# One conditioning slab in four of the lead: from a VectorE row sum to sixteen TensorE products

## The chip, the cores and the metric

The kernel runs on one core of one Trainium2 chip. The metric is the device time of one execution in microseconds. Four compute engines matter here: TensorE (PE; its weight loads are listed apart as PEld), VectorE (DVE), ScalarE (ACT) and, for a few constants, GpSimd (POOL). SyncE (SP) issues nearly all the transfers. Each engine works through its own instructions in order, and semaphores tie them together.

## The reference, cut to what matters

A two-layer decoder trunk over 256 tokens of width 2048. Every sublayer first scales and shifts its input with numbers made from a conditioning vector:

```python
cs = jax.nn.silu(c)
for l in range(DEPTH):
    mod = (cs @ ada_w[l] + ada_b[l])[:, None, :]
    sh_a, sc_a, g_a, sh_m, sc_m, g_m = jnp.split(mod, N_MOD, axis=-1)
    h = x * (1.0 + sc_a) + sh_a
    if l < N_A_LAYERS:
        y = gla_mixer(h, gla_w_in[l], ...)      # first step: h @ w_in
```

What the change touches is the very first of these: `sc_a` and `sh_a` of layer 0 (2048 numbers each), and the first products `h @ w_in` that need them.

## The kernel before, in words

Weights stream in from HBM once. A weight tile is 128 x 1024 numbers (0.5 MB) and goes through a ring of four slots: ScalarE rounds it to `w_hi` (line 380), VectorE makes the rest `w_lo = raw - w_hi` (line 767), and TensorE multiplies three products of halves (lines 1175, 1176 and 1179; twelve matmuls with 512 moving columns for a tile). The activations `h` are split into `h_hi` and `h_lo` in the same way.

The conditioning numbers come from "slabs". A slab is 128 output numbers x 2048 inputs (1 MB); before the change VectorE multiplies it by the row `cs`, spread over all partitions, and adds up along the row in one instruction (line 772, `accum_out` into a column of `mod_t`). `mod_done` counts the slabs.

The **lead** is the first stage. It has eight *pairs* (`pr` = 0 to 7). A pair is two groups of 128 features, and it needs four slabs: two of the scale, two of the shift. With them VectorE makes the coefficients `coef` of the pair (lines 956 and 957), ScalarE applies them to the turned input `xT` (line 539) and rounds to `h_hi` (line 542), VectorE makes `h_lo` (line 938), and TensorE then does a narrow product for the gates (line 1348) and the three weight tiles of the pair.

VectorE runs this one pair ahead, in *rounds*. Round `pr` (the loop at line 945) is: first slab of pair `pr`; `h_lo` of pair `pr-1`; then, in turn, a weight tile of pair `pr-1` and a slab of pair `pr`, until three tiles and four slabs are done; then the coefficients of pair `pr`. So the first slab of a round stands ahead of `h_lo`, and everything on TensorE for a pair follows that `h_lo`.

SP issues, for each pair, four slabs and then three tiles (lines 280 to 288). Slabs have eight buffers, so those of a pair reuse the buffers of the pair two before. A tile's load waits until VectorE has split the tile four before it (`lo_ready`, line 245); the slabs of the next pair are queued behind those loads.

After the lead come the rest of the layer and the second layer, a long stream of tiles with slabs of later sublayers in between.

Of the kernel before, what the change touches and what calls it, by code (L numbers as in the profile page):

```python
# [7 lines left out]
P = 128  # L8
D = 2048
SEQ = 256  # L10
TOK = SEQ // P
KT = D // P
# [36 lines left out]
LEAD, LEAD_BUFS = 2 * KT, 8  # L49
LEAD_MODS = 4  # L50
LEAD_TILES = 3

MOD_AT = {10: (1, 2, 4, 5, 7, 8, 10, 12, 13, 15), 8: tuple(range(1, 16, 2)), 6: (1, 4, 6, 9, 12, 14), 4: (1, 5, 9, 13), 2: (2, 8), 0: ()}

# [18 lines left out]
PAIRS = KT // 2  # L73
# [26 lines left out]
def build_kernel(nc, tiles, mods, c_t, x_rows, mod_b, ln_t, b1_t, bg_t, w_gl, wgu, normg_t, ln_rows, b2_rows, out):  # L100
    F32, F32R, BF16 = mybir.dt.float32, mybir.dt.float32r, mybir.dt.bfloat16
    ACT, ALU = mybir.ActivationFunctionType, mybir.AluOpType
    ctx = ExitStack()
    with ctx:
# [3 lines left out]
        def sem(name):  # L108
            return ctx.enter_context(nc.semaphore(name))
# [21 lines left out]
        mod_t = sb("mod_t", [P, N_MODT])  # L131
        mod_bt = sb("mod_bt", [P, N_MODT])
# [4 lines left out]
        coef = sb("coef", [P, 4, KT])  # L137
        coef2 = sb("coef2", [P, 4, KT])
        c_col = sb("c_col", [P, 2, KT])
# [6 lines left out]
        ps = ctx.enter_context(nc.psum_tensor("ps", [P, 8, 512], F32))  # L146
# [37 lines left out]
        lead_loaded = [sem(f"lead_loaded{i}") for i in range(LEAD_BUFS)]  # L184
        consts_made, sc_cleared = sem("consts_made"), sem("sc_cleared")
        c_diag, c_spread, diag_made = sem("c_diag"), sem("c_spread"), sem("diag_made")
        mod_b_loaded, gl_loaded = sem("mod_b_loaded"), sem("gl_loaded")
        xt_copied, lead_coef, gl_done = sem("xt_copied"), sem("lead_coef"), sem("gl_done")
        hi_ready, lo_ready, tile_used, mod_done = sem("hi_ready"), sem("lo_ready"), sem("tile_used"), sem("mod_done")
        c_ln, c_log, c_sig, cs_ready = sem("c_ln"), sem("c_log"), sem("c_sig"), sem("cs_ready")  # L190
        coef_ready, xn_ready, x_updated = sem("coef_ready"), sem("xn_ready"), sem("x_updated")
# [46 lines left out]
        @block.sync  # L238
        def _(sp):
            sp.dma_start(c_col[:, 0, :], c_t).then_inc(c_loaded, 16)  # L240
            sp.dma_start(mod_bt[:], mod_b).then_inc(mod_b_loaded, 16)

            def load_tile(t, slot, first=False, skipped=0):
                if not first:
                    sp.wait_ge(lo_ready, t - skipped - RING + 1)
                sp.dma_start(raw[:, slot, :], tiles[bass.ds(t, 1), :, :].rearrange("a p n -> p (a n)"))\
                  .then_inc(raw_loaded[slot], 16)

            def load_mod(a, slot, first=False):
                if not first:  # L250
                    sp.wait_ge(mod_done, a - 1)
                sp.dma_start(mod_w[:, slot, :], mods[bass.ds(a, 1), :, :].rearrange("a p n -> p (a n)"))\
                  .then_inc(mod_loaded[slot], 16)

            EARLY_FREE = [(h_turned, PAIRS * (H_GLAO + 1)), (src_lo, 56), (head_lo, SB_H // 2)]

            def load_early(e, j):
                if j == 0:
                    sp.wait_ge(*EARLY_FREE[e])
                sp.dma_start(early_raw[:, j, :], tiles[EARLY_AT[e] + j, :, :]).then_inc(early_loaded[j], 16)  # L260

            def body(t, a, per_body, at=None, n=BODY, skipped=0, early=False, ahead=None):
                at = at or mod_positions(per_body)
                for j in range(n):
                    if not early or j >= EARLY:
                        load_tile(t + j, j % RING, skipped=skipped)
                    if ahead is not None and j in EARLY_LOAD:
                        load_early(ahead, EARLY_LOAD.index(j))
                    if j in at:
                        load_mod(a + at[j], at[j] % 2)  # L270

            def load_lead(a):
                buf = a % LEAD_BUFS
                if a >= LEAD_BUFS:
                    sp.wait_ge(mod_done, a - LEAD_BUFS + 1)
                elif buf == LEAD_BUFS - 1:
                    sp.wait_ge(cs_ready, 1)
                sp.dma_start(lead_bufs[buf], mods[a, :, :]).then_inc(lead_loaded[buf], 16)

            for pr in range(PAIRS):  # L280
                for i in range(LEAD_MODS):
                    load_lead(LEAD_MODS * pr + i)
                    if pr == 0 and i == 0:
                        sp.dma_start(X[:], x_rows).then_inc(x_loaded, 16)
                        sp.dma_start(gl_w, w_gl).then_inc(gl_loaded, 16)
                for i in range(LEAD_TILES):
                    t = LEAD_TILES * pr + i
                    load_tile(t, t % RING, first=t < RING)
            body(T0["gq1"], LEAD, None, HALF_AT, HALF_BODY)
            for name, off, bodies, per in SCHEDULE:  # L290
                t = T0[name] + off
                if bodies == 1:
                    body(t, PLAN[t][0], per, skipped=early_before(t), early=t in EARLY_AT,
                         ahead=EARLY_AT.index(t + BODY) if t + BODY in EARLY_AT else None)
                    continue
                with sp.Fori(0, bodies) as b:
                    body(t + BODY * b, PLAN[t][0] + per * b, per, skipped=early_before(t))
            for half in range(2):
                for tok in range(TOK):
                    cols = slice(half * TW, (half + 1) * TW)  # L300
                    sp.wait_ge(x_updated, 3 + TOK * half + tok + 1)
                    sp.dma_start(out[tok * P:(tok + 1) * P, cols], X[:, tok, cols]).then_inc(out_stored, 16)
            sp.wait_ge(out_stored, 16 * 2 * TOK)
# [449 lines left out]
        def _(dve):  # L753
# [189 lines left out]


            for pr in range(PAIRS + 1):
                for i in range(LEAD_MODS):
                    if pr < PAIRS:
                        lead_mod(LEAD_MODS * pr + i)
                    if pr and i == 0:
                        lead_h(pr - 1)  # L950
                    if pr and i < LEAD_TILES:
                        lead_tile(LEAD_TILES * (pr - 1) + i)
                if pr < PAIRS:
                    a, kts = LEAD_MODS * pr, slice(2 * pr, 2 * pr + 2)
                    dve.wait_ge(mod_done, LEAD_MODS * (pr + 1))
                    nc.vector.scalar_tensor_tensor(coef[:, 0, kts], mod_t[:, a:a + 2], 1.0, mod_bt[:, a:a + 2], ALU.add, ALU.add)
                    nc.vector.tensor_tensor(coef[:, 1, kts], mod_t[:, a + 2:a + 4], mod_bt[:, a + 2:a + 4], ALU.add).then_inc(lead_coef, 1)  # L957

            g3 = lambda v: v.rearrange("p (j t) -> p j t", j=GJ)
            chunks = lambda v: v.rearrange("p (c t) -> p c t", t=CHUNK)  # L960
# [209 lines left out]
        def _(pe):  # L1170
# [12 lines left out]
            def stripe_tile(t, j, par, inputs=None, slot=None, bank=None):  # L1183
                pe.wait_ge(hi_ready, t - skipped[0] + 1)
                if inputs is not None:
                    pe.wait_ge(h_lo_ready, inputs)
                slot = j % RING if slot is None else slot
                bank = 2 * par if bank is None else bank
                parts = [(2 * (j % ST) + i, tok, slice(i * SW, (i + 1) * SW)) for i in range(2) for tok in range(TOK)]
                for kt, tok, c in parts:  # L1190
                    times_hi(ps[:, bank + tok, :], kt, tok, slot, c, kt == 0, more=True)
                pe.wait_ge(lo_ready, t - skipped[0] + 1)
                for kt, tok, c in parts:
                    last = times_lo(ps[:, bank + tok, :], kt, tok, slot, c, kt == KT - 1, more=True)
                last.then_inc(tile_used, 1)
# [143 lines left out]
            for pr in range(PAIRS):  # L1339
                turn_pair(H_GLA, pr, X)  # L1340

            pe.wait_ge(xt_copied, PAIRS)
            pe.wait_ge(gl_loaded, 16)
            for pr in range(PAIRS):
                pe.wait_ge(h_lo_ready, pr + 1)
                for kt in (2 * pr, 2 * pr + 1):
                    c = slice(kt * RANK, (kt + 1) * RANK)
                    last = mm(ps[0:RANK, 6, 0:SEQ], gl_w[:, c], xT[:, kt, :], start=kt == 0, stop=kt == KT - 1)  # L1348
                if pr == PAIRS - 1:
                    last.then_inc(gl_done, 1)  # L1350
                for i, bank in enumerate((2, 0, 4)):
                    t = LEAD_TILES * pr + i
                    stripe_tile(t, pr, None, slot=t % RING, bank=bank)

            def gates():
                pe.wait_ge(gl_copied, 1)
# [194 lines left out]
def _cols(v):  # L1551

    return v.reshape(-1, P).T
# [6 lines left out]
def _layout(x, c, ada_w, ada_b, ln_g, ln_b, gla_w_in, gla_w_gate_up, gla_b_gate, gla_norm_g, gla_w_out, kv_ada_w,  # L1560
# [9 lines left out]
    at = {"sh_a": 0, "sc_a": 1, "g_a": 2, "sh_m": 3, "sc_m": 4, "g_m": 5}  # L1570

    wa, ba = ada_w[0][:, :2 * D].T.reshape(2, PAIRS, 2, P, D)[::-1], ada_b[0][:2 * D].reshape(2, PAIRS, 2, P)[::-1]
    mods, mod_b = [wa.transpose(1, 0, 2, 3, 4).reshape(LEAD, P, D)], [_cols(ba.transpose(1, 0, 2, 3).reshape(-1))]
    for name in MODS[2:]:
        if name in ("sh_k", "sc_k"):
            w, b, i = kv_ada_w, kv_ada_b, int(name == "sc_k")
# [31 lines left out]
```

## Time and profile before

| what | value |
|---|---|
| runs of the kernel before, median (lowest to highest) | 2327.47 us (2323.48 to 2329.54) |
| the profiled execution, its time | 2329.34 us |
| its span in the trace, first to last instruction | 2327.6 us |
| TensorE busy in the span | 2252.4 us, 97% |
| VectorE busy | 1750.9 us, 75% |
| ScalarE busy | 1131.2 us, 49% |
| mean granted TensorE clock | 0.986 of full |

Busy time of TensorE is modelled from instructions that overlap, so 97% says that TensorE almost always had something in flight, not that it ran at its peak. A granted clock of 1.00 is 2.4 GHz and 0.50 is 1.2 GHz. Times of rows are microseconds from the start of the span.

### The profile page before, as it was taken

How to read it: one execution, taken by the hardware profiler on the slowest of the kernel's cores; microseconds unless marked ns; L12 is line 12 of the kernel's file. 1: busy time of each engine (PE TensorE's matmuls, PEld its weight loads, DVE VectorE, ACT ScalarE, POOL GpSimd, SP SyncE). 2: the span in 40 equal slices, each digit the busy share in tenths (PEclk: the TensorE clock that was granted, in tenths of full speed). 3: DMA queues.
4: the chain of work that ended last, by engine and by line, in shares of the span. 5: the costliest groups of instructions: out<-in, count | busy, mean ns of one | idle time of the engine just before them, and what ended most of it. 6: DMA issues, size and time to landing. Idle time of an engine off the chain costs nothing.

```text
span 2327.6 us, 30609 instructions
## 1 busy us (share of the span) xinstructions
PE 2252.4 (97%) x10180; PEld 1846.6 (79%) x10180; DVE 1750.9 (75%) x1701; ACT 1131.2 (49%) x1389; POOL 18.6 (1%) x42
## 2 busy tenths in 40 slices
PE   5799999999999999999999989999999999999997
PEld 3578877778888888888878878887888888888886
DVE  6889679888888888898777986667666445556656
ACT  3354455464444454444555555545444445444442
POOL 1000000000000000000000000000000000000000
PEclk8899999999999999999999999999999999999999
DMA  9979889859999999869859876664777655766563
GB/s 389 393 292 367 327 318 379 305 194 367 363 371 371 370 363 366 335 249 357 287 201 350 325 280 236 236 222 133 274 279 276 206 182 180 234 191 195 193 227 125
DMA packets 146393, 658.13 MB, mean 283 GB/s; under 512 B 16528, under 2 KB 16848, under 8 KB 115712
## 3 DMA queue, kind: packets, MB, share of 16 engines
q1 hardware_dynamic: 144000, 642.05, 75.5%
q0 software_dynamic: 2304, 14.92, 1.7%
q8 instruction: 53, 0.87, 0.1%
q14 instruction: 36, 0.29, 0.0%
HBM read 654.77 MB, written 2.13 MB: 282 GB/s over the span
## 4 chain that ended last, share of the span: by engine, by line
PE 82%; DVE 7%; DMA 5%; issue 3%; ACT 2%; SPq 0%; DVEq 0%; ACTq 0%
PE ps L1175 26%; PE ps L1179 26%; PE ps L1176 26%; DMA raw<-in_tiles 2%; DMA R<-in_mods 2%; DVE mod_w L772 2%; DVE w_lo L767 2%; PE ps L1272 2%; DMA mod_w<-in_mods 1%; ACT w_hi L380 1%; PE ps L1370 0%; PE ps L1385 0%; DVE R L772 0%; DVE X L907 0%; DVE X L847 0%
## 5 line engine op out<-in xcount | busy, mean ns | idle before, releaser
L767 DVE TENSOR_TENSOR w_lo<-raw,w_hi 128x1024 fp32r<-128x1024 f32 x756 | 918.5, 1222 | 506.4 <-ACT w_hi L380 456.6
L1175 PE MATMUL ps<-w_hi,h_hi 128*128 128x512 f32 x3024 | 1195.7, 395 | 0.3 <-ACT w_hi L380 0.2
L380 ACT ACTIVATE w_hi<-raw 128x1024 fp32r<-128x1024 f32 x756 | 798.1, 1060 | 808.7 <-PE ps L1179 597.6
L1176 PE MATMUL ps<-w_hi,h_lo 128*128 128x512 f32 x3024 | 1185.0, 392 | 0.0
L1179 PE MATMUL ps<-w_lo,h_hi 128*128 128x512 f32 x3024 | 816.6, 390 | 2.1 <-DVE w_lo L767 2.0
L1175 PEld LDWEIGHTS ps<-w_hi,h_hi 128*128 128x128 f32 x3024 | 572.1, 189 | 125.7 <-issue 5.9
L1179 PEld LDWEIGHTS ps<-w_lo,h_hi 128*128 128x128 f32 x3024 | 569.3, 188 | 123.9 <-DVE w_lo L767 4.3
L1176 PEld LDWEIGHTS ps<-w_hi,h_lo 128*128 128x128 f32 x3024 | 572.4, 189 | 117.4 <-issue 1.0
L772 DVE SCALAR_TENSOR_TENSOR mod_w<-mod_w,cs 128x2048 f32<-128x2048 f32 x200 | 457.0, 2285 | 19.4 <-DMA mod_w<-in_mods 12.2
L1075 DVE TENSOR_TENSOR h_lo<-R,h_hi 128x512 fp32r<-128x512 f32 x128 | 87.6, 684 | 7.6 <-ACT h_hi L669 7.6
L426 ACT ACTIVATE S<-ps,b1t 128x256 f32<-128x256 f32 x128 | 50.3, 476 | 70.7 <-PE ps L1272 70.7
L669 ACT ACTIVATE h_hi<-R 128x512 fp32r (+1 forms) x128 | 78.8, 616 | 0.0
L413 ACT ACTIVATE S<-ps 128x1024 f32<-128x1024 f32 x41 | 42.2, 1028 | 59.6 <-PE ps L1179 59.2
L539 ACT ACTIVATE R<-R,coef 128x256 f32<-128x256 f32 x16 | 8.7, 594 | 78.2 <-DVE coef L957 78.2
L1348 PE MATMUL ps<-R 128*16 128x256 f32 x32 | 11.5, 496 | 35.5 <-DVE h_lo L938 35.5
L772 DVE SCALAR_TENSOR_TENSOR R<-R,cs 128x2048 f32<-128x2048 f32 x16 | 36.6, 2287 | 9.3 <-DMA R<-in_mods 9.3
L1272 PEld LDWEIGHTS ps<-ident,S 128*128 128x128 f32 x336 | 39.2, 140 | 5.5
L1272 PE MATMUL ps<-ident,S 128*128 128x128 f32 x336 | 43.5, 272 | 0.0
L1056 DVE TENSOR_TENSOR R<-S 128x1024 f32 (+1 forms) x32 | 39.0, 1219 | 0.0
L1348 PEld LDWEIGHTS ps<-R 128*16 128x16 f32 x32 | 2.9, 109 | 41.6 <-DVE h_lo L938 25.2
L907 DVE TENSOR_TENSOR X<-X,R 128x1024 f32<-128x1024 f32 x24 | 29.2, 1218 | 0.0
L846 DVE TENSOR_TENSOR S<-ps,G 128x1024 f32<-128x1024 f32 (+1 forms) x20 | 19.9, 995 | 10.0 <-PE ps L1179 9.8
(162 smaller groups left out, 725.2 us busy)
## 6 DMA issues: line engine op xcount, KB each, us to landing
raw<-in_tiles SPq DMA_DIRECT2D x756, 512.0 KB, 4.6
mod_w<-in_mods SPq DMA_DIRECT2D x200, 1024.0 KB, 7.2
R<-in_mods SPq DMA_DIRECT2D x16, 1024.0 KB, 10.4
R<-in_ln_rows POOLq DMA_DIRECT2D x8, 1024.0 KB, 8.6
R<-in_tiles SPq DMA_DIRECT2D x12, 512.0 KB, 5.4
G<-in_mods SPq DMA_DIRECT2D x4, 1024.0 KB, 11.7
S<-in_mods SPq DMA_DIRECT2D x4, 1024.0 KB, 13.7
G<-g_rows POOLq DMA_DIRECT2D x4, 1024.0 KB, 9.0
```

Of the source, the lines that this page charges most:

```text
L380: nc.scalar.activation(w_hi[:, slot, :], raw[:, slot, :], ACT.Copy).then_inc(hi_ready, 1)
L413: nc.scalar.activation(dst, ps[:, 2 * par:2 * par + 2, :], ACT.Copy).then_inc(rows_copied, 1)
L426: ins = nc.scalar.activation(turned_buf[:, blk * SEQ:(blk + 1) * SEQ], ps[:, 6 + blk // 2, (blk % 2) * SEQ:(blk % 2 + 1) * SEQ], ACT.Relu, ...
L669: nc.scalar.activation(h_hi[:, slot:slot + 2, :], R[:, bass.ds(kt * SEQ, 2 * SEQ)].rearrange("p (a t) -> p a t", a=2), ACT.Copy).then_inc( ...
L767: nc.vector.tensor_tensor(w_lo[:, slot, :], raw[:, slot, :], w_hi[:, slot, :].bitcast(F32), ALU.subtract)\
L772: nc.vector.scalar_tensor_tensor(buf, buf, 1.0, cs[:], ALU.mult, ALU.mult, accum_out=mod_t[:, bass.ds(a, 1)]).then_inc(mod_done, 1)
L1056: nc.vector.tensor_tensor(R[:, bass.ds(i * TW, TW)], turned_buf, turned_buf, ALU.mult).then_inc(squared, 1)
L1075: nc.vector.tensor_tensor(h_lo[:, slot:slot + 2, :], R[:, bass.ds(kt * SEQ, 2 * SEQ)].rearrange("p (a t) -> p a t", a=2), h_hi[:, slot:slo ...
L1175: mm(dst, h_hi[:, kt, toks], w_hi[:, slot, c], start=start, stop=False, skip_group_check=more)
L1176: return mm(dst, h_lo[:, kt, toks], w_hi[:, slot, c], start=False, stop=False, skip_group_check=more)
L1179: return mm(dst, h_hi[:, kt, tok * P:(tok + 1) * P], w_lo[:, slot, c], start=False, stop=stop, skip_group_check=more)
L1272: last = nc.tensor.transpose(ps[:, 6 + blk // 2, o:o + P], rows[:, tok * SW + blk * P:tok * SW + (blk + 1) * P], ident[:])
```

## The change

Of the four slabs of a pair, the last (index 3, the second half of the shift) is no longer summed by VectorE. On the host it is laid out the other way round, inputs on the partitions, and TensorE sums it with sixteen matmuls of a 128 x 128 stationary block and one moving column of `c_col`, into one column of PSUM bank 7. The size of the slab stays 1 MB. VectorE adds the bias from there. The slab is loaded first of its pair, and a slab's load waits for the whole pair whose buffers it reuses.

```diff
+LEAD_ORDER = (3, 0, 1, 2)
...
                 if a >= LEAD_BUFS:
-                    sp.wait_ge(mod_done, a - LEAD_BUFS + 1)
+                    sp.wait_ge(mod_done, LEAD_MODS * (a // LEAD_MODS - 1))
...
             for pr in range(PAIRS):
-                for i in range(LEAD_MODS):
+                for i in LEAD_ORDER:
                     load_lead(LEAD_MODS * pr + i)
...
             for pr in range(PAIRS + 1):
-                for i in range(LEAD_MODS):
+                for i in range(LEAD_MODS - 1):
                     if pr < PAIRS:
                         lead_mod(LEAD_MODS * pr + i)
                     if pr and i == 0:
                         lead_h(pr - 1)
-                    if pr and i < LEAD_TILES:
+                    if pr:
                         lead_tile(LEAD_TILES * (pr - 1) + i)
                 if pr < PAIRS:
...
-                    dve.wait_ge(mod_done, LEAD_MODS * (pr + 1))
...
+                    dve.wait_ge(mod_done, LEAD_MODS * pr + LEAD_MODS - 1)
+                    dve.wait_ge(lead_shift, pr + 1)
...
+                    nc.vector.tensor_tensor(coef[:, 1, kt + 1:kt + 2], ps[:, 7, pr:pr + 1], mod_bt[:, a + 3:a + 4], ALU.add).then_inc(lead_coef, 1)
...
+            def second_shift(pr):
+                a = LEAD_MODS * pr + LEAD_ORDER[0]
+                slab = lead_bufs[a % LEAD_BUFS]
+                pe.wait_ge(lead_loaded[a % LEAD_BUFS], 16 * (a // LEAD_BUFS + 1))
+                for kt in range(KT):
+                    last = mm(ps[:, 7, pr:pr + 1], slab[:, kt * P:(kt + 1) * P], c_col[:, 0, kt:kt + 1], start=kt == 0, stop=kt == KT - 1)
+                last.then_inc(lead_shift, 1)
...
             pe.wait_ge(xt_copied, PAIRS)
+            second_shift(0)
...
             for pr in range(PAIRS):
...
                 for i, bank in enumerate((2, 0, 4)):
                     t = LEAD_TILES * pr + i
                     stripe_tile(t, pr, None, slot=t % RING, bank=bank)
+                if pr + 1 < PAIRS:
+                    second_shift(pr + 1)
```

On VectorE, round 2 of the lead (mod_w, R: buffers of the slabs; mod_w,mod_t<-mod_w,cs is a slab's sum). Before:

```order
L772 SCALAR_TENSOR_TENSOR mod_w,mod_t<-mod_w,cs 128x2048 [waits lead_loaded0]
L938 TENSOR_TENSOR h_lo<-R,h_hi 128x512 [waits h_hi_ready]
L767 TENSOR_TENSOR w_lo<-raw,w_hi 128x1024 [waits hi_ready]
L772 SCALAR_TENSOR_TENSOR mod_w,mod_t<-mod_w,cs 128x2048 [waits lead_loaded1]
L767 TENSOR_TENSOR w_lo<-raw,w_hi 128x1024 [waits tile_used,hi_ready]
L772 SCALAR_TENSOR_TENSOR R,mod_t<-R,cs 128x2048 [waits lead_loaded2]
L767 TENSOR_TENSOR w_lo<-raw,w_hi 128x1024 [waits tile_used,hi_ready]
L772 SCALAR_TENSOR_TENSOR R,mod_t<-R,cs 128x2048 [waits lead_loaded3]
L956 SCALAR_TENSOR_TENSOR coef<-mod_t,mod_bt 128x2 [waits mod_done]
L957 TENSOR_TENSOR coef<-mod_t,mod_bt 128x2
```

The same round in the changed kernel (its line 774 is 772 of before, 940 is 938, 769 is 767):

```order
L774 SCALAR_TENSOR_TENSOR mod_w,mod_t<-mod_w,cs 128x2048 [waits lead_loaded0]
L940 TENSOR_TENSOR h_lo<-R,h_hi 128x512 [waits h_hi_ready]
L769 TENSOR_TENSOR w_lo<-raw,w_hi 128x1024 [waits hi_ready]
L774 SCALAR_TENSOR_TENSOR mod_w,mod_t<-mod_w,cs 128x2048 [waits lead_loaded1]
L769 TENSOR_TENSOR w_lo<-raw,w_hi 128x1024 [waits tile_used,hi_ready]
L774 SCALAR_TENSOR_TENSOR R,mod_t<-R,cs 128x2048 [waits lead_loaded2]
L769 TENSOR_TENSOR w_lo<-raw,w_hi 128x1024 [waits tile_used,hi_ready]
L959 SCALAR_TENSOR_TENSOR coef<-mod_t,mod_bt 128x2 [waits lead_shift,mod_done]
L960 TENSOR_TENSOR coef<-mod_t,mod_bt 128x1
L961 TENSOR_TENSOR coef<-ps,mod_bt 128x1
```

The fourth sum is gone, and the coefficients now wait for `lead_shift`, which TensorE raises.

On TensorE, the end of a pair's third tile and the start of the next pair's work. Before:

```order
L1179 MATMUL ps<-w_lo,h_hi 128x512 [waits lo_ready]
L1179 MATMUL ps<-w_lo,h_hi 128x512 x3
L1348 MATMUL ps<-R 16x256 [waits h_lo_ready]
L1348 MATMUL ps<-R 16x256
L1175 MATMUL ps<-w_hi,h_hi 128x512 [waits hi_ready]
```

The same place in the changed kernel, behind the three tiles of pair 0 (1183 is 1179 of before, 1361 is 1348; the moving column is c_col, the stationary block is of slab 7, which lies in S):

```order
L1183 MATMUL ps<-w_lo,h_hi 128x512 [waits lo_ready]
L1183 MATMUL ps<-w_lo,h_hi 128x512 x3
L1351 MATMUL ps<-c_col,S 128x1 [waits lead_loaded7]
L1351 MATMUL ps<-c_col,S 128x1 x15
L1361 MATMUL ps<-R 16x256 [waits h_lo_ready]
```

The sixteen products for pair `pr` stand on TensorE behind all three tiles of pair `pr-1`, and the third of these tiles needs the `w_lo` that VectorE makes last in round `pr`.

On SP, the first loads. Before:

```order
L278 DMA mod_w<-in_mods 128x2048
L284 DMA X<-in_x_rows 128x4096
L285 DMA R<-in_w_gl 128x256
L278 DMA mod_w<-in_mods 128x2048
L278 DMA R<-in_mods 128x2048 x2
L246 DMA raw<-in_tiles 128x1024 x3
L278 DMA R<-in_mods 128x2048 x2
L278 DMA G<-in_mods 128x2048
L278 DMA S<-in_mods 128x2048 [waits cs_ready]
```

and in the changed kernel:

```order
L280 DMA R<-in_mods 128x2048
L286 DMA X<-in_x_rows 128x4096
L287 DMA R<-in_w_gl 128x256
L280 DMA mod_w<-in_mods 128x2048 x2
L280 DMA R<-in_mods 128x2048
L248 DMA raw<-in_tiles 128x1024 x3
L280 DMA S<-in_mods 128x2048 [waits cs_ready]
L280 DMA R<-in_mods 128x2048 x2
L280 DMA G<-in_mods 128x2048
```

Slab 7, in S, has moved from the last to the first place of pair 1, with its wait for `cs_ready`; the slab that VectorE needs first in a round is now the second to come.

## Rows read from the trace of the kernel before

**Rows 1.** The page's head and its busy times.

```profile
span 2327.6 us, 30609 instructions
PE 2252.4 (97%) x10180; PEld 1846.6 (79%) x10180; DVE 1750.9 (75%) x1701; ACT 1131.2 (49%) x1389; POOL 18.6 (1%) x42
```

**Rows 2.** Busy times by stretch: lead from 23.5 on, and after; granted clock, DMA.

```profile
23.50:131.10 107.60, 78.51 (x280) 56.18 (x280) 93.02 (x101) 34.41 (x46) 1.81 (x1) 0.83 0.97 391
200.00:400.00 200.00, 199.11 (x923) 160.31 (x923) 162.72 (x155) 96.97 (x128) 1.05 (x2) 1.00 0.90 344
400.00:2327.60 1927.60, 1897.03 (x8644) 1568.53 (x8642) 1420.93 (x1380) 952.63 (x1167) 8.38 (x16) 1.00 0.75 269
```

**Rows 3.** Timeline of VectorE in the lead: start, length, instruction, [idle before <-releaser].

```profile
27.35 2.29 DVE L772 SCALAR_TENSOR_TENSOR R<-R,cs 128x2048 f32<-128x2048 f32 x1 [3.76 <-DMA R<-in_mods]
...
41.27 2.29 DVE L772 SCALAR_TENSOR_TENSOR mod_w<-mod_w,cs 128x2048 f32<-128x2048 f32 x1 [0.71 <-DMA mod_w<-in_mods]
...
47.44 1.22 DVE L767 TENSOR_TENSOR w_lo<-raw,w_hi 128x1024 fp32r<-128x1024 f32 x1
48.58 2.28 DVE L772 SCALAR_TENSOR_TENSOR R<-R,cs 128x2048 f32<-128x2048 f32 x1
...
54.33 0.15 DVE L957 TENSOR_TENSOR coef<-mod_t,mod_bt 128x2 f32<-128x2 f32 x1
56.38 2.29 DVE L772 SCALAR_TENSOR_TENSOR R<-R,cs 128x2048 f32<-128x2048 f32 x1 [1.90 <-DMA R<-in_mods]
...
115.35 2.29 DVE L772 SCALAR_TENSOR_TENSOR R<-R,cs 128x2048 f32<-128x2048 f32 x1 [2.70 <-DMA R<-in_mods]
...
128.40 0.15 DVE L957 TENSOR_TENSOR coef<-mod_t,mod_bt 128x2 f32<-128x2 f32 x1
```

**Rows 4.** Timeline of TensorE: pairs 0, 1, 5, 6; first and last group.

```profile
30.40 1.86 PE L1348 MATMUL ps<-R 128*16 128x256 f32 x4 [13.26 <-DVE h_lo L938]
...
41.66 1.07 PE L1179 MATMUL ps<-w_lo,h_hi 128*128 128x512 f32 x4
44.23 1.04 PE L1348 MATMUL ps<-R 128*16 128x256 f32 x4 [1.49 <-DVE h_lo L938]
...
52.59 1.07 PE L1179 MATMUL ps<-w_lo,h_hi 128*128 128x512 f32 x4
...
102.40 1.89 PE L1348 MATMUL ps<-R 128*16 128x256 f32 x4 [4.51 <-DVE h_lo L938]
...
113.53 1.07 PE L1179 MATMUL ps<-w_lo,h_hi 128*128 128x512 f32 x4
118.31 1.69 PE L1348 MATMUL ps<-R 128*16 128x256 f32 x4 [3.71 <-DVE h_lo L938]
...
128.24 1.07 PE L1179 MATMUL ps<-w_lo,h_hi 128*128 128x512 f32 x4
```

**Rows 5.** The chain that ended last, in order of time: start, length, what.

```profile
63.80 0.33 SPq L246
64.17 5.96 DMA mod_w<-in_mods
...
138.53 0.91 PE ps L1179 x4
```

**Rows 6.** Timeline of TensorE: runs of short matmuls with 128-column weights.

```profile
13.43 3.71 PE L1285 MATMUL ps<-ident,X 128*128 128x128 f32 x32 [1.94 <-DMA X<-in_x_rows]
...
230.06 11.35 PE L1370 MATMUL ps<-R 128*64 128x64 f32 x96
```

**Rows 7.** Timeline of TensorE's weight loads in pair 2: one at half clock, one at full.

```profile
61.75 0.33 PEld L1175 LDWEIGHTS ps<-w_hi,h_hi 128*128 128x128 f32 x1
...
65.51 0.19 PEld L1175 LDWEIGHTS ps<-w_hi,h_hi 128*128 128x128 f32 x1
```

**Rows 8.** Stretches later on: short matmuls of line 1370, and behind line 1360.

```profile
230.00:241.40 11.40, 11.40 (x98) 10.33 (x98) 3.27 (x3) 0.00 (x0) 0.00 (x0) 1.00 0.85 347
149.30:152.80 3.50, 3.50 (x10) 2.73 (x9) 3.50 (x3) 1.91 (x1) 0.00 (x0) 0.52 0.74 307
```

More of the change, by code:

```diff
@@ L188, in build_kernel @@
         xt_copied, lead_coef, gl_done = sem("xt_copied"), sem("lead_coef"), sem("gl_done")
+        lead_shift = sem("lead_shift")
         hi_ready, lo_ready, tile_used, mod_done = sem("hi_ready"), sem("lo_ready"), sem("tile_used"), sem("mod_done")
@@ L280, in _ @@
             for pr in range(PAIRS):
-                for i in range(LEAD_MODS):
+                for i in LEAD_ORDER:
                     load_lead(LEAD_MODS * pr + i)
-                    if pr == 0 and i == 0:
+                    if pr == 0 and i == LEAD_ORDER[0]:
                         sp.dma_start(X[:], x_rows).then_inc(x_loaded, 16)
@@ L950, in _ @@
                         lead_h(pr - 1)
-                    if pr and i < LEAD_TILES:
+                    if pr:
                         lead_tile(LEAD_TILES * (pr - 1) + i)
                 if pr < PAIRS:
-                    a, kts = LEAD_MODS * pr, slice(2 * pr, 2 * pr + 2)
-                    dve.wait_ge(mod_done, LEAD_MODS * (pr + 1))
-                    nc.vector.scalar_tensor_tensor(coef[:, 0, kts], mod_t[:, a:a + 2], 1.0, mod_bt[:, a:a + 2], ALU.add, ALU.add)
-                    nc.vector.tensor_tensor(coef[:, 1, kts], mod_t[:, a + 2:a + 4], mod_bt[:, a + 2:a + 4], ALU.add).then_inc(lead_coef, 1)
+                    a, kt = LEAD_MODS * pr, 2 * pr
+                    dve.wait_ge(mod_done, LEAD_MODS * pr + LEAD_MODS - 1)
+                    dve.wait_ge(lead_shift, pr + 1)
+                    nc.vector.scalar_tensor_tensor(coef[:, 0, kt:kt + 2], mod_t[:, a:a + 2], 1.0, mod_bt[:, a:a + 2], ALU.add, ALU.add)
+                    nc.vector.tensor_tensor(coef[:, 1, kt:kt + 1], mod_t[:, a + 2:a + 3], mod_bt[:, a + 2:a + 3], ALU.add).then_inc(mod_done, 1)
+                    nc.vector.tensor_tensor(coef[:, 1, kt + 1:kt + 2], ps[:, 7, pr:pr + 1], mod_bt[:, a + 3:a + 4], ALU.add).then_inc(lead_coef, 1)
             g3 = lambda v: v.rearrange("p (j t) -> p j t", j=GJ)
@@ L1572, in _layout @@
     wa, ba = ada_w[0][:, :2 * D].T.reshape(2, PAIRS, 2, P, D)[::-1], ada_b[0][:2 * D].reshape(2, PAIRS, 2, P)[::-1]
-    mods, mod_b = [wa.transpose(1, 0, 2, 3, 4).reshape(LEAD, P, D)], [_cols(ba.transpose(1, 0, 2, 3).reshape(-1))]
+    lead_mods = wa.transpose(1, 0, 2, 3, 4).reshape(LEAD, P, D)
+    second = lead_mods[LEAD_ORDER[0]::LEAD_MODS]
+    lead_mods[LEAD_ORDER[0]::LEAD_MODS] = second.reshape(PAIRS, P, KT, P).transpose(0, 3, 2, 1).reshape(PAIRS, P, D).copy()
+    mods, mod_b = [lead_mods], [_cols(ba.transpose(1, 0, 2, 3).reshape(-1))]
     for name in MODS[2:]:
```

## The prediction

> **What bounds the kernel now.** I read the busy times first: TensorE is busy 97% of the span, VectorE 75% [rows 1]. A mean over the whole hides the one stage the change touches, so next I split the span. Behind the lead TensorE is busy 199.11 of 200.00 us and 1897.03 of 1927.60 us [rows 2]: what is late there at its start stays late to the end. In the lead from 23.5 to 131.1 us TensorE is busy only 78.51 of 107.60 us, VectorE 93.02 us, and the DMA engines have a share of 0.97 at 391 GB/s [rows 2]. So the lead is held by slabs and VectorE, and TensorE has about 29 us to spare in it. That is the case for the change, and the question is whether this spare time lies where the new work is put.
>
> For that I read the timelines. On VectorE a round begins at 27.35, 41.27 and 56.38 us, the last at 115.35 us [rows 3]: six rounds in 88.0 us, 14.67 us each. VectorE works 13.2 us of a round (41.27 to 54.48) and then waits for the next slab (0.71, 1.90, 2.70 us) [rows 3]. The coefficients of the last pair are done at 128.40 + 0.15 = 128.55 us [rows 3]. On TensorE a pair starts 2.96 us after its round (44.23 against 41.27, 118.31 against 115.35) [rows 3, 4], since `h_lo` stands behind the first slab. It then works without a break through the narrow product and three tiles; the last group of four counts 0.91 us until the next thing can follow [rows 5]. The lengths are 12.2 us (30.40 to 42.57), 9.3 us (44.23 to 53.50), 12.0 us (102.40 to 114.44) and 10.8 us (118.31 to 129.15) [rows 4]. They differ by the granted clock: behind a gap of 3.71 or 4.51 us the narrow product takes 1.69 to 1.89 us, behind one of 1.49 us it takes 1.04 [rows 4].
>
> Now the two timelines together: TensorE ends a pair's tiles 12.2 us or more after the round began (53.50 - 41.27), and before the change nobody on VectorE waits for that end. It overlaps with the next round. VectorE itself has the third `w_lo` ready a slab ahead of the coefficients at 54.33 us [rows 3], at about 52.
>
> **The change part by part.**
>
> *Removed on VectorE*: one slab sum of each round, 2.28 us as at 48.58 us [rows 3]. Eight of them are 18 us of VectorE. With one small operation more, VectorE's own work in a round falls from 13.2 to 11.1 us.
>
> *Added on TensorE*: sixteen fp32 matmuls a pair. An fp32 matmul of the program appears as two in the trace: line 1348 has two a pair in the program and x4 there [rows 4]. So 32 passes, each with a 128-column weight load and one moving column. No row has one moving column. The nearest: 96 passes with 64 moving columns in 11.35 us, 118 ns each, and 32 with 128 moving columns in 3.71 us, 116 ns each [rows 6]. Half the columns save nothing, so the weight load sets the pace and I take 118 ns: 3.8 us. Bounds: nothing below, as no row excludes that single-column passes are hidden; above, at half clock a weight load takes 0.33 for 0.19 us [rows 7], 118 x 0.33 / 0.19 = 205 ns, 6.6 us. The Trainium skill, TensorE: Matmul & The Clock Gate, section LDWEIGHTS, gives a load of 128 columns as 128 / 1.2 ns, an estimate of 107 ns a pass and 3.4 us a pair; the sum below would be 2.5 us smaller by it. The row's 118 ns decides here.
>
> *Moved, and this decides it*: the coefficients of a pair wait for these passes, the passes stand behind the three tiles of the pair before, and these stand behind `h_lo`, which is in the same VectorE round. What ran side by side becomes one loop: first slab and `h_lo`, narrow product, three tiles, 32 passes, coefficients, and only then the next round, since VectorE has nothing else to go on with behind the waiting instruction. ScalarE's scaling, `h_hi` and the rounding of the next tiles wait for the same coefficients. The sum of a round:
> - to the start of TensorE: 2.96 us [rows 3, 4]
> - the pair on TensorE: 11.1 us. That is the mean over the seven pairs of the lead, whose first and last are shown with the fastest [rows 4]; the new gap between passes and the next narrow product is 0.5 + 2.96 = 3.5 us, as at 118.31 us, so I don't count on the fast 9.3
> - the passes: 3.8 us
> - signal, three small operations for two (54.33 is one, 0.15 us), start of the next slab: 0.5 us.
>
> Together 18.4 us, against 14.67.
>
> *Slabs*: the first of a pair is now the one VectorE doesn't use. SP is released by the second `w_lo` of the round, at 47.44 + 1.14 - 41.27 = 7.3 us into it [rows 3]; the issue takes 0.4 and the first slab lands 5.96 us later [rows 5]; the second needs 1.05 MB more, at 391 / 0.97 = 403 GB/s [rows 2] 2.6 us. So it is there 16.3 us into the round: hidden behind 18.4, but a floor for any shorter round. The new wait on the buffers costs nothing, because SP passes that second `w_lo` only a whole round after the pair two before was finished.
>
> *The start*: slab 7 goes ahead of slab 4, so round 1 begins at 27.35 + 2.6 = 29.95 us. The queue doesn't run dry meanwhile: that round's wait of 3.76 us is for data already queued [rows 3]. The passes of pair 0 fall between the transposes, which end at 17.1 us [rows 6], and the coefficients at 23 us, hidden behind slabs 0 to 2, which still come as before.
>
> *The sum*: round 1 with TensorE cold as before, 2.96 + 12.2 + 3.8 + 0.5 = 19.5, ends at 49.4 us (before 41.27). Rounds 2 to 7 at 18.4 end with the coefficients at 49.4 + 110.4 = 159.8 us. Before it was 128.55: 31.3 us later. Pair 7 then starts behind a gap of about 3 us, some 0.4 us more at the lower clock. In all +31.7 us on the profiled execution's 2329.34 (span 2327.6 and 1.7 around it), 2361.0 us. That execution lies 1.9 above the median 2327.47, so I state **2359 us**.
>
> **The rivals.**
> - *TensorE stays at full clock*, because it now idles less of each round; 9.3 us for a pair. For it: the 64-column passes ran 11.40 us at a clock of 1.00 [rows 8]. Against: a gap of 3.5 us remains. A round would be 2.96 + 9.3 + 3.8 + 0.5 = 16.6 us, hardly above the floor of the slabs at 16.3. With 16.3 and cheap passes (1.5 us) as the end: 29.95 + 17.2 + 5 x 16.3 + 14.3 = 142.9, so +14; with 17.3 it is +25. Times 2341 to 2352. Chance 22%.
> - *The passes or the clock cost more*: after line 1360, also short matmuls, the clock was 0.52 from 149.30 to 152.80 us [rows 8]. If the passes themselves run at half clock, 6.6 us, and the pair takes 12.0, a round is 22.1 us: +56. Times from 2366 to 2384. Chance 15%.
> - *Not slower*: the wait is not felt, because TensorE ends its tiles and passes by the time VectorE comes to the coefficients, and the slabs set the pace. It decides at a round of 14.67: with 9.3 for the pair, the passes must take no more than 1.9 us, 59 ns each, half of the nearest row, and the second slab must come 1.6 us earlier than worked out. Then four slabs and three tiles, 5.77 MB, at 403 GB/s give 14.3 a round, and the last ends 11.1 after its start: 29.95 + 6 x 14.3 + 11.1 = 126.9, 1.7 us earlier than before, 2326 us. More than 7 us to gain would need rounds of 13.4, 430 GB/s. Chance 8%: 6 for no change, 2 for faster.
>
> **How the numbers follow.** The forecast itself, rounds of 17.3 to 19.5 us, +25 to +38, 2352 to 2366 us: 55%. The slower cases together: 92%. A change of 0.3%, 7 us, is about what a measurement of this kernel can tell from none; that is half of the smallest slower case. The range runs from the floor of the slabs, 2341, to 2376, where half of the dear case lies outside (7%), and leaves out the not-slower one (8%): 15%.
>
> **What would show it.** In the changed kernel's profile: VectorE's wait before the first coefficient instruction of each round is released by TensorE's new line, some 6 us each; rounds begin about 18 us apart; DMA share in the lead falls well below 0.97, with pauses; the passes are 32 a pair at about 118 ns. Behind the lead nothing changes but its start. The prediction is wrong if rounds stay near 14 to 15 us, if VectorE's wait goes to the slabs instead (then the floor, not the loop, is the bound), or if the passes are far from 3.8 us.

## The result and the profile after

| | time | runs |
|---|---|---|
| before | 2326.93 us (2323.48 to 2329.54) | 4 |
| changed | 2360.66 us (2359.60 to 2363.27) | 4 |
| ratio | 1.0148, 95% interval 1.0132 to 1.0164 | |

The change makes the kernel slower by 1.5%. The profiled execution took 2360.51 us with a span of 2358.8, 31.2 us longer than before. The head of the changed kernel's page and its busy times, against [rows 1]:

```profile
span 2358.8 us, 31122 instructions
PE 2287.0 (97%) x10436; PEld 1880.3 (80%) x10436; DVE 1734.1 (74%) x1693; ACT 1130.9 (48%) x1389; POOL 18.6 (1%) x42
```

VectorE's busy time fell by 16.8 us, TensorE's rose by 34.6. Neither number says where the time went. The stretches do: the lead from 23.5 us to the last coefficients, and everything behind (columns: busy time and instructions of PE, PEld, DVE, ACT, POOL, then granted clock, DMA share, GB/s).

```profile
23.50:161.00 137.50, 107.78 (x506) 84.83 (x506) 77.37 (x94) 32.34 (x43) 0.44 (x1) 0.76 0.77 307
430.00:2358.00 1928.00, 1898.94 (x8661) 1570.70 (x8659) 1424.17 (x1383) 955.27 (x1171) 8.38 (x16) 1.00 0.75 269
```

The last 1928 us are what they were [rows 2]. In the lead the DMA share fell from 0.97 to 0.77: the transfers that ran almost without a pause now pause. The timeline of VectorE, round 2 (from 48.15), the ends of rounds 2 and 3, and the last round, with the wait in brackets:

```profile
48.15 2.28 DVE L774 SCALAR_TENSOR_TENSOR mod_w<-mod_w,cs 128x2048 f32<-128x2048 f32 x1
...
57.71 1.22 DVE L769 TENSOR_TENSOR w_lo<-raw,w_hi 128x1024 fp32r<-128x1024 f32 x1
66.88 0.16 DVE L959 SCALAR_TENSOR_TENSOR coef<-mod_t,mod_bt 128x2 f32<-128x2 f32 x1 [7.96 <-PE ps L1351]
...
67.10 2.28 DVE L774 SCALAR_TENSOR_TENSOR R<-R,cs 128x2048 f32<-128x2048 f32 x1
...
85.26 0.16 DVE L959 SCALAR_TENSOR_TENSOR coef<-mod_t,mod_bt 128x2 f32<-128x2 f32 x1 [7.39 <-PE ps L1351]
...
142.07 2.28 DVE L774 SCALAR_TENSOR_TENSOR R<-R,cs 128x2048 f32<-128x2048 f32 x1
...
160.41 0.15 DVE L961 TENSOR_TENSOR coef<-ps,mod_bt 128x1 f32<-128x1 f32 x1
```

VectorE is through with its third tile at 58.9 us and stands still until 66.88, for TensorE. TensorE in the same rounds:

```profile
51.10 1.89 PE L1361 MATMUL ps<-R 128*16 128x256 f32 x4 [3.27 <-DVE h_lo L940]
...
62.24 1.07 PE L1183 MATMUL ps<-w_lo,h_hi 128*128 128x512 f32 x4
63.15 3.63 PE L1351 MATMUL ps<-c_col,R 128*128 128x1 f32 x32
70.05 1.89 PE L1361 MATMUL ps<-R 128*16 128x256 f32 x4 [3.27 <-DVE h_lo L940]
...
80.28 1.07 PE L1183 MATMUL ps<-w_lo,h_hi 128*128 128x512 f32 x4
81.19 3.96 PE L1351 MATMUL ps<-c_col,S 128*128 128x1 f32 x32
```

Read the two together: first slab at 48.15, narrow product at 51.10, third tile's last group at 62.24, 32 passes from 63.15 to 66.78, coefficients at 66.88, next first slab at 67.10. It is one loop, in which each engine waits for the other in turn. Two lines from the list of waits of the lead say it (total in us, times, longest):

```profile
DVE coef L959 <- PE ps L1351: 54.3, 8, 8.0
...
DVE R L774 <- DMA R<-in_mods: 5.4, 1, 5.4
```

Seven of the eight waits for TensorE are 7.4 to 8.0 us long; the other, of 0.8 us, is for the passes of pair 0. Six rounds, from 48.15 - 18.42 = 29.73 to 142.07 us, take 18.72 us each, against 14.67 before.

### The profile page after: what moved, and what is told of

It is laid out like the page before. It is cut to its first block, busy times and chain, and to the rows that moved or that the text cites. A ratio compares the mean times of both kernels' runs of the same rounds, so it can differ in the third digit from the quotient of the medians.

```text
span 2358.8 us, 31122 instructions
## 1 busy us (share of the span) xinstructions
PE 2287.0 (97%) x10436; PEld 1880.3 (80%) x10436; DVE 1734.1 (74%) x1693; ACT 1130.9 (48%) x1389; POOL 18.6 (1%) x42
## 4 chain that ended last, share of the span: by engine, by line
PE 87%; DVE 6%; DMA 2%; issue 2%; ACT 2%; DVEq 0%; SPq 0%; ACTq 0%
PE ps L1179 27%; PE ps L1180 27%; PE ps L1183 27%; DMA raw<-in_tiles 2%; DVE mod_w L774 2%; PE ps L1276 2%; PE ps L1351 1%; DVE w_lo L769 1%; DMA R<-in_mods 1%; PE ps L1361 1%; ACT w_hi L382 0%; PE ps L1385 0%; PE ps L1400 0%; PE ps L1289 0%; DVE X L849 0%
## 5 line engine op out<-in xcount | busy, mean ns | idle before, releaser
L1361 PEld LDWEIGHTS ps<-R 128*16 128x16 f32 x32 | 3.4, 129 | 36.9 <-DVE h_lo L940 23.6
L774 DVE SCALAR_TENSOR_TENSOR R<-R,cs 128x2048 f32<-128x2048 f32 x12 | 27.4, 2285 | 5.6 <-DMA R<-in_mods 5.6
## 6 DMA issues: line engine op xcount, KB each, us to landing
G<-in_mods SPq DMA_DIRECT2D x4, 1024.0 KB, 13.1
```

Source lines behind the costliest of these rows:

```text
L774: nc.vector.scalar_tensor_tensor(buf, buf, 1.0, cs[:], ALU.mult, ALU.mult, accum_out=mod_t[:, bass.ds(a, 1)]).then_inc(mod_done, 1)
```

## The experiments

The same reading of every kernel: the mean of six rounds (start of the first slab of round 1 to that of round 7), the end of the last coefficients, and the time. Rounds and coefficients are read from one profiled execution of each kernel. A kernel marked "one run" was timed once, beside one run of the kernel before on that chip (2327.72); ratios have their 95% interval.

| kernel | round, us | last coefficients, us | time, us | ratio to before |
|---|---|---|---|---|
| before | 14.67 | 128.55 | 2326.93 | |
| changed | 18.72 | 160.56 | 2360.66 | 1.0148 (1.0132 to 1.0164) |
| load_order_back | 18.54 | 158.52 | 2356.26 | one run |
| columns_64 | 18.20 | 157.61 | 2356.80 | one run |
| wait_removed | 16.03 | 137.34 | 2342.46 | one run |
| one_pass_of_sixteen | 15.75 | 138.90 | 2338.29 | one run |
| passes_first | 16.02 | 136.83 | 2335.48 | 1.0035 (1.0022 to 1.0049) |
| passes_mid_old_order | 15.25 | 135.31 | 2336.56 | 1.0036 (1.0024 to 1.0049) |
| mid_64_columns | 14.73 | 130.46 | 2329.10 | 1.0007 (0.9997 to 1.0017) |
| mid_64_third_slab | 14.58 | 125.80 | 2328.70 | 1.0007 (0.9998 to 1.0015) |
| fourth_sum_left_out | 14.50 | 125.12 | 2324.11 | 0.9988 (0.9979 to 0.9997) |

The theory: the wait for passes that stand behind the tiles closes a loop over both engines, and this loop sets the round. Rivals: the slab that VectorE needs comes second; the passes' own length; TensorE's clock; and, behind all of them, that nothing was to be gained since slabs set the round anyway.

**load_order_back.** The changed kernel, slabs loaded in the old order.

```diff
-                for i in LEAD_ORDER:
+                for i in range(LEAD_MODS):
...
```

> The changed kernel with the slabs loaded in their old order (0, 1, 2, 3); the passes stay behind the three tiles. Theory (the loop through the coefficients sets the round): rounds stay at 18.7 us as in the changed kernel, only round 1 starts about 2.4 us earlier, at 27.3 us; so about 2358 us. Rival (the slab that VectorE needs coming second is what costs): rounds fall towards 14.7 us and the time to 2340 us or less.

Rounds stayed at 18.54 us, as expected: while the loop holds, the order of the loads decides little but the start. Round 1 began 1.5 us earlier, at 28.26 and not at 27.3 us, because the passes of pair 0 now wait for the last of the first four slabs and took 6.41 us.

**wait_removed.** The passes run where they are, no coefficient waits for them, and their sums are left out of the result.

```diff
+                    sp.wait_ge(lead_shift, a // LEAD_MODS - 1)
...
-                    dve.wait_ge(lead_shift, pr + 1)
...
-  nc.vector.tensor_tensor(coef[:, 1, kt + 1:kt + 2], ps[:, 7, pr:pr + 1], mod_bt[:, a + 3:a + 4], ...)
+  nc.vector.tensor_tensor(coef[:, 1, kt + 1:kt + 2], mod_t[:, a + 2:a + 3], mod_bt[:, a + 3:a + 4], ...)
```

> All passes run where the changed kernel has them, but the coefficients take another slab's sum for the second shift and don't wait for the passes; the loads wait for the passes before they reuse the buffer. Theory (the wait closes the loop): VectorE's waits of 7 to 8 us go, rounds are set by the second slab, 15 to 16.3 us, 2334 to 2343 us. Rival (TensorE has no room for 3.8 us more a round): rounds stay above 18 us, 2355 us or more.

Its waits in the lead:

```profile
DVE R L775 <- DMA R<-in_mods: 22.2, 4, 6.3
...
DVE mod_w L775 <- DMA mod_w<-in_mods: 14.5, 3, 4.9
```

The wait for TensorE is gone and the last coefficients come 23.2 us earlier than in the changed kernel, with every pass still run. So the wait is what costs, not the room on TensorE; but little of that room is left, since TensorE stands idle for only 0.3 to 2.2 us ahead of five of the pairs 1 to 7 and not at all ahead of the other two. The next floor shows at once: 36.7 us of waiting for slabs, rounds of 15.7 to 15.8 us for five of the six. The passes cost once more at the end, where they stand ahead of the last pair:

```profile
140.68 3.79 PE L1351 MATMUL ps<-c_col,S 128*128 128x1 f32 x32
144.40 1.89 PE L1361 MATMUL ps<-R 128*16 128x256 f32 x4
```

and in the kernel before:

```profile
131.12 1.04 PE L1348 MATMUL ps<-R 128*16 128x256 f32 x4 [1.82 <-DVE h_lo L938]
```

That narrow product begins 13.3 us later than before. So the span is 13.1 us longer though the coefficients are only 8.8 later.

**one_pass_of_sixteen.** The wait stays, the passes shrink.

```diff
-                for kt in range(KT):
+                for kt in range(1):
...
```

> The changed kernel with one of the sixteen matmuls of a pair, so the second shift is summed over 128 of 2048 inputs only; place and wait as in the changed kernel. Theory: a round loses 15/16 of the passes, 3.5 us of 18.7, but the second slab is there only 16.3 us into a round; rounds 16.3 us, coefficients of the last pair about 17 to 20 us earlier than in the changed kernel, 2341 to 2344 us. If the floor of the slabs doesn't exist: rounds of 15.2 us, 2336 us. Rival (the wait and the clock cost, the passes don't): rounds above 17.5 us, 2352 us or more.

Its waits in the lead:

```profile
DVE coef L959 <- PE ps L1351: 28.0, 7, 4.7
...
DVE R L774 <- DMA R<-in_mods: 7.8, 3, 6.2
```

A round fell by 3.0 us of the 3.6 taken away. Neither estimate was met: rounds of 16.3 us (2341 to 2344 us) and of 15.2 us (2336 us) lie on either side of the measured 15.75 us and 2338.29 us. The wait for TensorE, 3.4 us and more a round, and waits of 0.2 to 1.3 us for slabs in five of rounds 2 to 7 are both there: this kernel sits where the loop and the slabs meet.

**columns_64.** Each pass streams 64 equal columns instead of one.

```diff
-  last = mm(ps[:, 7, pr:pr + 1], slab[...], c_col[:, 0, kt:kt + 1], ...)
+  last = mm(ps[:, 7, 0:64], slab[...], c_col[:, 0, kt:kt + 1].to_broadcast([P, 64]), ...)
```

> The changed kernel with 64 equal moving columns in each of the sixteen matmuls in place of one. Theory on the passes' price: a pass is set by its weight load, so they still take 3.6 to 4.1 us a pair. On the clock: in the changed kernel it falls to 0.50 during the passes or just behind them; with 64 columns it stays at 1.00 through them, as in the 64-column products of line 1370. If it then still falls in the gap of 3.3 us, a pair on TensorE takes 10.8 for 11.1 to 12.0 us and the time is 2355 to 2359 us; if it doesn't, 9.3 us, rounds near 16.6, about 2343 us. Rival (the columns have a price): the passes take over 5 us and the time rises above 2368 us.

TensorE's granted clock (the third number from the end), first in the changed kernel (passes from 43.77 to 47.84, then the gap and the next pair), then in this one (passes, gap, next pair):

```profile
43.77:46.80 3.03, 3.03 (x29) 3.03 (x28) 0.00 (x0) 0.00 (x0) 0.00 (x0) 1.00 1.02 430
46.80:47.84 1.04, 1.03 (x6) 0.94 (x5) 0.00 (x0) 0.00 (x0) 0.00 (x0) 0.50 0.97 410
48.00:57.00 9.00, 5.89 (x14) 3.65 (x15) 9.00 (x11) 4.56 (x6) 0.00 (x0) 0.50 0.57 206
```

```profile
63.37:67.00 3.63, 3.63 (x33) 3.54 (x31) 0.00 (x0) 0.00 (x0) 0.00 (x0) 1.00 1.01 427
67.00:70.30 3.30, 0.04 (x1) 0.00 (x0) 3.15 (x7) 2.78 (x5) 0.00 (x0) 1.00 0.80 326
71.00:74.80 3.80, 3.80 (x11) 2.57 (x10) 3.80 (x5) 1.08 (x2) 0.00 (x0) 0.56 0.42 140
```

The passes took 3.68 us with 64 columns, about what the shortest took with one (3.63). In this round of the changed kernel the clock fell in the middle of the passes, as in four of its seven rounds; in the other three the passes ran at 1.00 to their end, and it fell in the gap. With 64 columns it held through the passes in every round, and in the one shown it fell only after the gap. The gain is 0.5 us a round, and the time of 2356.80 us lies in the range that was expected for a clock that still falls in the gap. What half clock behind the gap costs this run doesn't show: a pair still takes 11.1 us in the mean, against the 9.3 of the fast pair before [rows 4], so by estimate some 1.8 us a round of it remain.

**passes_first.** The passes for the next pair go ahead of the pair's own work.

```diff
             for pr in range(PAIRS):
+                if pr + 1 < PAIRS:
+                    pe.wait_ge(lead_coef, pr + 1)
+                    second_shift(pr + 1)
                 pe.wait_ge(h_lo_ready, pr + 1)
...
-                if pr + 1 < PAIRS:
-                    second_shift(pr + 1)
```

> The passes of the next pair stand on TensorE ahead of the pair's narrow product, as soon as VectorE has read the column before; load order 3, 0, 1, 2 as in the changed kernel. Theory: the loop is open, the coefficients find the passes done, VectorE doesn't wait for TensorE. Rounds are then set by the second slab of a pair, 16.3 us by the estimate, 2341 us; or, if the queue is quicker without pauses, by its bytes, 14.3 us, 2327 us. Rival (TensorE has no room): rounds above 17.5 us, 2350 us or more.

Its waits in the lead:

```profile
DVE R L774 <- DMA R<-in_mods: 21.9, 4, 6.2
DVE mod_w L774 <- DMA mod_w<-in_mods: 14.7, 3, 5.1
```

As wait_removed, with no sum left out: VectorE waits for slabs only, 4.8 to 6.2 us a round. It is 25 us faster than the changed kernel: moving one call undoes the loop. The time lies between the two that were expected, since a round is 16.0 us.

**passes_mid_old_order.** The passes behind the pair's first tile, the old load order.

```diff
-                for i in LEAD_ORDER:
+                for i in range(LEAD_MODS):
...
                     stripe_tile(t, pr, None, slot=t % RING, bank=bank)
-                if pr + 1 < PAIRS:
-                    second_shift(pr + 1)
+                    if i == 0 and pr + 1 < PAIRS:
+                        pe.wait_ge(lead_coef, pr + 1)
+                        second_shift(pr + 1)
```

> The passes of the next pair stand on TensorE behind the first tile of the pair, and the slabs are loaded in the old order 0, 1, 2, 3. Theory: no loop and no late slab; TensorE's work of a round, 9.3 to 11 plus 3.8 us, fits, VectorE's is 11.1, and the DMA engines set the round at 13.9 to 14.3 us. The last round ends 11.1 us after its start, not 13.2. Coefficients of the last pair 3 to 7 us earlier than in the kernel before: 2320 to 2324 us. Rival (a slab summed by TensorE gains nothing anywhere): 2327 us or more.

The expectation failed: 2336.56 us, not 2320 to 2324. TensorE's timeline shows why:

```profile
54.14 3.62 PE L1351 MATMUL ps<-c_col,R 128*128 128x1 f32 x32
57.63 0.69 PE L1179 MATMUL ps<-w_hi,h_hi 128*128 128x512 f32 x1
...
61.11 1.09 PE L1183 MATMUL ps<-w_lo,h_hi 128*128 128x512 f32 x4
62.04 0.39 PE L1179 MATMUL ps<-w_hi,h_hi 128*128 128x512 f32 x1
...
64.85 1.04 PE L1361 MATMUL ps<-R 128*16 128x256 f32 x4
```

There is no gap any more, and the tile behind the passes takes 4.4 us (57.63 to 62.04) for the 2.8 of the next (62.04 to 64.85). From 57.90 to 61.10 us the clock was 0.50:

```profile
57.90:61.10 3.20, 3.20 (x8) 2.43 (x8) 3.20 (x7) 2.86 (x5) 0.00 (x0) 0.50 1.02 425
```

Here TensorE itself was the bound, at half clock for part of each round, and VectorE waited for it in every round:

```profile
DVE coef L959 <- PE ps L1351: 36.9, 8, 7.4
```

**mid_64_columns and mid_64_third_slab.** The same with 64 columns, as in columns_64; the second kernel also loads TensorE's slab third (its edit against the first):

```diff
-                for i in range(LEAD_MODS):
+                for i in (0, 1, 3, 2):
```

> As passes_mid_old_order (passes behind the first tile, old load order), with 64 equal moving columns a matmul. There TensorE was busy without a gap and its clock fell to 0.50 behind the passes, so that the second tile took 4.4 us or more for 2.72 and a pair with its passes 14.6 to 16.2 us. Theory: with 64 columns the clock stays at 1.00, a pair takes 1.0 + 3 x 2.72 + 3.7 = 12.9 us, TensorE is no longer the bound, rounds are set by the slabs at about 14.3 us, the coefficients of the last pair come at 126 to 128 us (before 128.55): 2322 to 2326 us. Rival (it is the order of the work on TensorE, not its clock): rounds stay at 15.4 us, 2335 us.

> As mid_64_columns, with the slab of TensorE loaded third of its pair instead of last. Theory: in the other kernel the passes may wait some 0.6 us for their slab; here they don't, and VectorE's third slab comes just in time; 0 to 4 us less than mid_64_columns, 2320 to 2325 us. Rival (slabs set the round whatever their order): the same time within 2 us.

Both are as fast as the kernel before within what can be told, and 32 us faster than the change. In the round of mid_64_columns shown here the passes and the tiles behind them ran at full clock:

```profile
65.65:69.30 3.65, 3.65 (x33) 3.65 (x33) 3.17 (x3) 0.00 (x0) 0.00 (x0) 1.00 0.82 296
69.30:75.10 5.80, 5.67 (x26) 4.34 (x26) 3.37 (x7) 4.57 (x6) 0.00 (x0) 1.00 0.99 414
```

VectorE's waits for the passes fell from 36.9 us in passes_mid_old_order to 17.9. But the gain forecast for the two kernels did not come: 2329.10 and 2328.70 us, not 2322 to 2326 and 2320 to 2325, and the same within 2 us, as the rival for the second said. Waits of mid_64_third_slab in the lead:

```profile
DVE R L774 <- DMA R<-in_mods: 15.9, 5, 4.2
...
DVE mod_w L774 <- DMA mod_w<-in_mods: 7.3, 3, 2.7
...
DVE coef L959 <- PE ps L1351: 2.1, 1, 2.1
```

VectorE hardly waits for TensorE any more but for slabs: 21.4 us ahead of the first slabs of rounds 1 to 7 (the first line also holds a wait of 1.86 us in round 0). In the kernel before its seven such waits make 12.5 us, four in the line below and three of 0.71, 0.56 and 2.30 us on `mod_w`:

```profile
DVE R L772 <- DMA R<-in_mods: 8.9, 4, 3.8
```

The profiled execution of mid_64_third_slab ended the lead 2.8 us earlier than that of the kernel before; over 12 runs (2324.19 to 2330.27) nothing of that can be told.

**fourth_sum_left_out.** What would be the most to gain.

```diff
-                for i in LEAD_ORDER:
+                for i in range(LEAD_MODS):
...
-                    dve.wait_ge(lead_shift, pr + 1)
+                    dve.wait_ge(lead_loaded[(a + 3) % LEAD_BUFS], 16 * ((a + 3) // LEAD_BUFS + 1))
...
-  nc.vector.tensor_tensor(coef[:, 1, kt + 1:kt + 2], ps[:, 7, pr:pr + 1], mod_bt[:, a + 3:a + 4], ...)
+  nc.vector.tensor_tensor(coef[:, 1, kt + 1:kt + 2], mod_t[:, a + 2:a + 3], mod_bt[:, a + 3:a + 4], ...)
...
-            second_shift(0)
...
-                    second_shift(pr + 1)
```

> The second shift is left out: nobody sums the fourth slab, its coefficient takes another slab's sum. The slab is still loaded, in the old order, and its landing is waited for. So VectorE has three sums a round, TensorE none, and there is no wait between the two: the most that any way of moving this sum could give. Theory (the slabs set the round, with or without the fourth sum): VectorE's waits for slabs grow from 0.6 to 2.7 us to about 3 to 5 us, rounds stay at 14.3 to 14.7 us, the last round may end 2 us earlier; 2322 to 2328 us. Rival (VectorE sets the round, so 18 us are to be had): rounds of 12 to 13 us, 2315 us or less.

The stretch of its lead, and then its waits there:

```profile
23.50:125.00 101.50, 75.45 (x267) 54.39 (x268) 76.50 (x91) 30.64 (x40) 0.00 (x0) 0.82 0.99 400
```

```profile
DVE R L774 <- DMA R<-in_mods: 16.1, 4, 5.1
...
DVE mod_w L774 <- DMA mod_w<-in_mods: 10.3, 3, 4.4
```

With a quarter of the sums gone and nothing in their place, a round takes 14.50 us for 14.67, and the kernel gains 0.12% (0.03 to 0.21%), about 3 us. The DMA share is 0.99. The 18 us of VectorE could not have come out while the slabs are loaded as they are. Of the 16 us of sums left out in seven rounds (7 x 2.28), 14 came back as longer waits for slabs, 26.4 us for 12.5. The profiled execution took 2319.55 us, the lowest of eleven; the gain is read from all eleven.

## Why the prediction was right

2359 us was forecast, 2360.66 measured; the mechanism held, and so did its sum, with two errors in it that cancelled (round 1 and the rounds behind it, below). Point by point:

| step of the prediction | forecast | measured |
|---|---|---|
| round 1 begins | 29.95 us | 29.73 |
| first slab to narrow product | 2.96 us | 2.95 |
| a pair on TensorE | 11.1 us | 11.0 to 12.1, mean of seven 11.5 |
| the passes of a pair | 3.8 us | 3.63 to 4.07; 5.77 for pair 0 |
| signal to next first slab | 0.5 us | 0.3 to 0.7 |
| VectorE's wait for TensorE in a round | some 6 us | 7.4 to 8.0 |
| a round | 18.4 us | 18.72 |
| last coefficients | 159.8 us | 160.56 |
| span against before | +31.7 us | +31.2 |
| time against before, by medians | +31.7 us | +33.7 |

*The loop decides it.* Shown: without the wait, or with the passes in another place, VectorE's waits for TensorE vanish and 18 to 25 us come back (wait_removed, passes_first); load order and columns alone, inside the loop, return about 4 us each, by one run of each. The prediction's wait of some 6 us doesn't follow from its own sum: a round of 18.4 us less VectorE's 11.1 us of work leaves 7.3.

*The passes at 118 ns each.* Behind the tiles of a pair they took 113 to 127 ns, and streaming 64 columns instead of one changed little (3.68 us, 115 ns), as the argument from the two short rows said [rows 6]. The longer ones are those in which the clock fell, with weight loads of up to 0.34 us for 0.19. The estimate of 107 ns from the Trainium skill (TensorE: Matmul & The Clock Gate, LDWEIGHTS) was 6 to 16% too low here. Pair 0 was out of this range:

```profile
18.11 5.77 PE L1351 MATMUL ps<-c_col,R 128*128 128x1 f32 x32 [1.12 <-ACT R L535]
```

That is 180 ns a pass, at a mean clock of 0.62. The prediction had these passes hidden behind slabs 0 to 2; VectorE waited 0.78 us for them, but round 1 then waited 5.44 us more for its slab, so nothing was lost.

*The floor of the slabs.* It was put at 16.3 us into a round and is 15.7 to 16.0 in ten of the twelve rounds of wait_removed and passes_first (17.3 and 16.8 in the other two). The term that was too long is the landing: in round 2 of wait_removed SP's first slab load goes out 7.8 us into the round (forecast 7.3), and the second slab is there 8.0 us later (forecast 9.0). The floor was rightly hidden in the changed kernel, and became the bound as soon as the loop was open. That it is the order of the slabs that makes it 16.0 us, for 14.5 to 14.7 in mid_64_columns, mid_64_third_slab and fourth_sum_left_out, which load the slab of index 3 third or last, is argued from VectorE's waits; no run changes the order alone outside the loop.

*The clock.* The pair was put at the mean of the seven before, 11.1 us. It came at 11.5: the narrow product now runs at half clock in every round (1.89 us, before 1.04 to 1.89 and 1.49 in the mean), which is 0.4 us. The rival with a full clock, 9.3 us, was never near.

*Round 1* was the term furthest off: 19.5 us forecast with a cold pair of 12.2 us, 18.42 measured with one of 11.0. The other six made up for it, 0.3 us each. That the last coefficients came within 0.8 us of the forecast is therefore luck in part: 1.1 us too much in one round stand against 2.0 too little in six. The last term, 0.4 us more for pair 7, did not show in the end: its narrow product began 32.0 us later than before, the span ended 31.2 later.

*The other side.* The rival "not slower" gave 1.7 us of gain where slabs set the pace. fourth_sum_left_out shows 3 us as the size of that prize, so it was rightly a small one. That slabs set the round before the change too, and not VectorE's 13.2 us of work, the prediction said only through its DMA share; it is shown now.

What stays open: why the runs of mid_64_third_slab don't show the 2.8 us by which its profiled execution ended the lead earlier. One trace of it is no evidence against 12 runs, and the two profiled executions lie at opposite ends of their kernels' runs: 2329.34 us is near the top of the kernel before (2323.48 to 2329.54), 2325.48 us the second lowest of the twelve.

## What to carry to other kernels

When work is moved to an idle engine, ask where in that engine's order it stands and what its result waits behind, not how many idle microseconds the stage has: here 29 us of idle TensorE time were not to be had at the end of each pair, and the same call in another place cost 25 us less. Before moving work off an engine, leave it out and time that; the prize here was 3 us, since the engine would only have waited for its data instead. A floor that is hidden today (the slab that comes second) becomes the bound when the one above it is removed.

## What was not expected of the hardware

The granted clock fell from 1.00 to 0.50 while TensorE was at work: in the changed kernel 3.03 us into the passes of one moving column shown above, with weight loads busy for 3.03 of those 3.03 us, and in passes_mid_old_order right behind the passes shown, at about 57.6 us, where TensorE had had no gap since 31.38 us. The Trainium skill (TensorE: Matmul & The Clock Gate, HAM oscillation) tells of waits without matmuls between bursts as what brings the clock down. These rows show it coming down in a stretch without such a wait.

With 64 columns the clock stayed at 1.00 through all the passes of columns_64 and mid_64_third_slab. In mid_64_columns two of the eight groups of passes ran otherwise. That of pair 0 began at 0.50 behind a wait of 3.98 us and took 7.06 us. That of pair 6 began at 1.00 behind a wait of 0.86 us, and the clock fell while it ran:

```profile
110.08 4.55 PE L1351 MATMUL ps<-c_col,R 128*128 128x64 f32 x32 [0.86 <-DMA R<-in_mods]
```

So the rows don't give a rule for when the clock falls. In the round shown of passes_mid_old_order the fall cost 1.6 us of the next tile (4.4 for 2.8 us). passes_mid_old_order and mid_64_columns, which differ in the columns alone, took 2336.56 and 2329.10 us.
